# The last norm of a two-model chain, done by token halves inside the last products

### What is the reference?

```python
def sq_relu_mlp(h, w1, w2):
    return jnp.square(jax.nn.relu(h @ w1)) @ w2

def rmsnorm(x, g):
    xf = x.astype(jnp.float32)
    y = xf * lax.rsqrt(jnp.mean(xf * xf, axis=-1, keepdims=True) + RMS_EPS)
    return (y * g.astype(jnp.float32)).astype(x.dtype)

# second_block, last lines:
        h = h + sq_relu_mlp(rmsnorm(h, norm_mlp_g[i]), mlp_w1[i], mlp_w2[i]).astype(h.dtype)
    return rmsnorm(h, final_norm_g)
```

### What does the change do?

In the fourth round the last two pairs are done in a new order: b11, t2, t3, b21, t4 of pair 2 and then of pair 3, which ends the first half of the tokens with product 23, and then t1 of both and b22 of both, which ends the second half with product 27. Chunks are turned by token halves (sixteen groups of four transposes, through four PSUM banks), as they are; the squares are taken by ScalarE from the turned chunks in PSUM, four instructions of 128x128 for a half, each with its sum along the features written to a column (the last half alone is squared in one instruction and summed by VectorE). The norm's weights come as a row on all partitions, by a DMA in the first round, and VectorE multiplies by them where it copies a half out of PSUM. The root is taken for each half of the tokens; tiles 0 to 3 are scaled by VectorE while products 25 to 27 run, tiles 4 to 6 by VectorE and tile 7 by ScalarE at the end. GpSimd's sum, the 32 matmuls, ScalarE's multiplication by the weights and the load of the weights as columns are gone.

```diff
-        last_square = nc.alloc_sbuf_tensor_at("last_square", [P, S], F32, offset=tail0 + 12 * KB)
-        last_sum = nc.alloc_sbuf_tensor_at("last_square_sum", [P, S], F32, offset=inv.manual_sbuf_range[0])
-        inv_col = nc.alloc_sbuf_tensor_at("inv_rms_by_token", [P, TT], F32, offset=tail0 + 16 * KB)
+        last_square = nc.alloc_sbuf_tensor_at("last_square", [P, 4, P], F32, offset=tail0 + 12 * KB)
+        last_gain = nc.alloc_sbuf_tensor_at("last_gain_row", [P, KC, P], F32, offset=inv.manual_sbuf_range[0])
+        row_squares = nc.alloc_sbuf_tensor_at("row_squares_by_chunk", [P, TT, KC], F32, offset=tail0 + 16 * KB)
+        row_square = nc.alloc_sbuf_tensor_at("row_squares", [P, TT], F32, offset=tail0 + 16 * KB + 256)
+        inv_col = nc.alloc_sbuf_tensor_at("inv_rms_by_token", [P, TT], F32, offset=tail0 + 16 * KB + 288)
...
-        LAST_ORDER = (0, 4, 1, 5, 2, 6, 7, 3)
-        def down_bank(j, x):
+        DOWN_LAST = DOWN[:14] + [(j, x) for j in (2, 3) for x in ("b11", "t2", "t3", "b21", "t4")] + [(j, x) for x in ("t1", "b22") for j in (2, 3)]
+        LAST_AT = {y: n for n, y in enumerate(y for y in DOWN_LAST if y[1] != "b11")}
+        TURNS = {14: [(0, 0)], 15: [(4, 0)], 16: [(1, 0)], 17: [(5, 0)], 18: [(0, 1)], 19: [(2, 0)], 20: [(6, 0)], 21: [(4, 1)],
+                 22: [(1, 1), (5, 1)], 23: [(3, 0)], 24: [(7, 0)], 25: [(6, 1)], 26: [(7, 1)], 27: [(2, 1)], 28: [(3, 1)]}
+        TURN_AT = {y: n for n, y in enumerate(y for q in sorted(TURNS) for y in TURNS[q])}
+        def last_product(c, h):
+
+            return c % 4, (("b21", "b22"), ("t4", "t1"))[c // 4][h]
+        def down_list(kind):
+            return (DOWN_LAST, LAST_AT) if kind == "last" else (DOWN, TAKEN_AT)
+        def down_bank(j, x, kind="mid"):
+            if kind == "last" and j == 3 and x in ("t1", "b22"):
+                return DOWN_BANK["b11"]
             return 4 * (j == 1) + DOWN_BANK[x]
...
+                if g == 0:
+                    sp.dma_start(last_gain[:, :, :].rearrange("p k n -> p (k n)"), t["final_norm_g_2"].partition_broadcast(P)).then_inc(last_gain_landed, 16)
+            for by, n, c in ((out_by_dve, 1, 0), (out_by_dve, 2, 1), (out_by_dve, 3, 2), (out_by_dve, 4, 3),
+                             (out_by_dve, 5, 4), (out_by_act, 1, 7), (out_by_dve, 6, 5), (out_by_dve, 7, 6)):
...
-            sum_squares(last_chunk, last_squared, last_summed, last_sum, [last_square])
...
-            def turn_chunk(i):
-
-                c = LAST_ORDER[i]
-                pe.wait_ge(last_scaled, i + 1)
-                if i >= 2:
-                    pe.wait_ge(last_copied, i - 1)
-                for t in range(TT):
-                    last = pe.transpose(psum[:, 4 + 2 * (i % 2) + t // 4, (t % 4) * P:(t % 4) * P + P], hacc_o[:, c, t * P:t * P + P], ident[:, :])
+            def turn_half(c, h):
+
+                e = TURN_AT[c, h]
+                pe.wait_ge(down_taken, taken.value(LAST_AT[last_product(c, h)] + 1))
+                if e == 0:
+                    pe.wait_ge(down_taken, taken.value(LAST_AT[1, "b22"] + 1))
+                if e >= 4:
+                    pe.wait_ge(last_copied, e - 3)
+                for t in range(4):
+                    last = pe.transpose(psum[:, 4 + e % 4, t * P:t * P + P], hacc_o[:, c, (4 * h + t) * P:(4 * h + t + 1) * P], ident[:, :])
                 last.then_inc(last_turned, 1)
...
-                turn_at = {16: 0, 17: 1, 20: 2, 21: 3, 24: 4, 25: 5} if kind == "last" else {}
-                for q, (j, x) in enumerate(DOWN):
+                products, taken_at = down_list(kind)
...
                     elif x in ("b11", "t3", "t1"):
-                        if kind != "first" or j != 1:
+                        if kind == "last" and (j, x) == (3, "t1"):
+                            wait_taken(3, "b21")
+                        elif kind == "last" and (j, x) == (2, "t1"):
+                            wait_taken(0, "b22")
+                        elif kind != "first" or j != 1:
...
                     for k in range(4):
+                        if kind == "last" and q == N_DOWN - 1 and k == 2:
+                            for y in TURNS[q]:
+                                turn_half(*y)
...
-                    if q in turn_at:
-                        if turn_at[q] == 1:
-                            pe.wait_ge(down_taken, taken.value(TAKEN_AT[1, "b22"] + 1))
-                        turn_chunk(turn_at[q])
+                    for y in TURNS.get(q, ()) if kind == "last" and q < N_DOWN - 1 else ():
+                        turn_half(*y)
...
-            turn_chunk(6)
-            for part, x in enumerate((last_sum, last_square)):
-                pe.wait_ge(*((last_squared, KC) if part else (last_summed, KC)))
-                for c in range(TT):
-                    last = pe.matmul(psum[:, MEAN_BANK, c:c + 1], x[:, c * P:c * P + P], mean_of[:, 0:1], start=(part == c == 0), stop=(part == 1), skip_group_check=True)
-            last.then_inc(last_mean, 1)
-            turn_chunk(7)
...
-            def last_chunk_scaled(i):
-                c = LAST_ORDER[i]
-                act.wait_ge(last_chunk, i + 1)
-                act.wait_ge(last_summed, i + 1)
-                act.activation(last_square[:, :], hacc_o[:, c, :], ACT.Square).then_inc(last_squared, 1)
-                act.activation(hacc_o[:, c, :], hacc_o[:, c, :], ACT.Copy, scale=gains[:, 5, c:c + 1]).then_inc(last_scaled, 1)
+            def square_half(c, h):
+
+                e = TURN_AT[c, h]
+                act.wait_ge(last_turned, e + 1)
+                if e:
+                    act.wait_ge(last_squared, e)
+                bank = psum[:, 4 + e % 4, :]
+                if (c, h) == (3, 1):
+                    act.activation(last_square[:, :, :].rearrange("p t n -> p (t n)"), bank, ACT.Square).then_inc(last_squared, 1)
+                    return
+                for t in range(4):
+                    ins = act.activation(last_square[:, t, :], bank[:, t * P:t * P + P], ACT.Square, accum_out=row_squares[:, 4 * h + t, c:c + 1])
+                ins.then_inc(last_squared, 1)
+            def last_norm(h):
+                ts = slice(4 * h, 4 * h + 4)
+                act.wait_ge(last_summed, 1 + 2 * h)
+                act.activation(inv_col[:, ts], row_square[:, ts], ACT.Ln, bias=eps_col[:, 0:1], scale=1.0 / D).then_inc(last_root, 1)
+                act.wait_ge(last_root, 2 * h + 1)
+                act.activation(inv_col[:, ts], inv_col[:, ts], ACT.Exp, scale=-0.5).then_inc(last_root, 1)
...
-                    if q in scale_at:
-                        last_chunk_scaled(scale_at[q])
+                        down_weights_hi(q + LEAD, kind == "first", products)
+                    if kind == "last" and q == 26:
+                        last_norm(0)
+                    for y in TURNS.get(q - 1, ()) if kind == "last" else ():
+                        square_half(*y)
...
-            last_chunk_scaled(6)
-            last_chunk_scaled(7)
-            act.wait_ge(last_mean, 1)
-            act.activation(inv_col[:, :], psum[:, MEAN_BANK, 0:TT], ACT.Ln, bias=eps_col[:, 0:1]).then_inc(last_root, 1)
-            act.wait_ge(last_root, 1)
-            act.activation(inv_col[:, :], inv_col[:, :], ACT.Exp, scale=-0.5).then_inc(last_root, 1)
-            act.wait_ge(last_root, 2)
-            act.wait_ge(last_copied, KC)
-            for t in range(5, TT):
-                act.activation(out_nat[:, t, :].rearrange("p (k n) -> p k n", k=KC), hacc_o[:, :, t * P:t * P + P], ACT.Copy, scale=inv_col[:, t:t + 1]).then_inc(out_by_act, 1)
+            for q in (27, 28):
+                for y in TURNS[q]:
+                    square_half(*y)
+            last_norm(1)
+            act.wait_ge(last_root, 4)
+            act.wait_ge(last_copied, 16)
+            t = TT - 1
+            act.activation(out_nat[:, t, :].rearrange("p (k n) -> p k n", k=KC), hacc_o[:, :, t * P:t * P + P], ACT.Copy, scale=inv_col[:, t:t + 1]).then_inc(out_by_act, 1)
...
-            def copy_turned(i):
-
-                c, b = LAST_ORDER[i], 4 + 2 * (i % 2)
-                dve.wait_ge(last_turned, i + 1)
-                dve.tensor_copy(hacc_o[:, c, :], psum[:, b:b + 2, :].rearrange("p b n -> p (b n)")).then_inc(last_copied, 1)
-            def take_product(q):
-
-                j, x = DOWN[q]
+            def copy_turned(c, h):
+
+                e = TURN_AT[c, h]
+                dve.wait_ge(last_squared, e + 1)
+                dst = hacc_o[:, c, h * HALF:h * HALF + HALF].rearrange("p (t n) -> p t n", n=P)
+                dve.tensor_tensor(dst, psum[:, 4 + e % 4, :].rearrange("p (t n) -> p t n", n=P), last_gain[:, c:c + 1, :].to_broadcast([P, 4, P]), ALU.mult).then_inc(last_copied, 1)
+            def sum_rows(h):
+
+                ts = slice(4 * h, 4 * h + 4)
+                if h:
+                    dve.wait_ge(last_squared, 16)
```

(135 more changed lines are left out.)

### What does the profiler show before the change?

How to read it: one execution, slowest core, us unless ns; L and a number is a source line. 1 busy time by engine, 2 the same in 40 slices (tenths; PEclk the granted TensorE clock), 3 DMA queues, 4 the chain that set the end, 5 groups by cost and what they waited for, 6 DMA issues and landing times.

```text
span 3140.2 us, 41151 instructions
## 1 busy us (share of the span) xinstructions
PE 3054.4 (97%) x14594; PEld 2491.2 (79%) x14594; DVE 1886.1 (60%) x2257; ACT 1110.5 (35%) x1502; POOL 598.6 (19%) x1031
## 2 busy tenths in 40 slices
PE   8999999999999999998998899999999999989997
PEld 6888888878888888886886788888887788878886
DVE  6545454557677676776337455555555566666666
ACT  4111111245445454454134344444433222222223
POOL 1000000024444344443043222222202000000002
PEclk9999999999999999999999999999999999999998
DMA  3111111131111011114311211111121556597771
GB/s 102 54 42 53 41 53 43 45 101 34 47 33 53 27 53 47 33 47 138 110 48 36 91 37 37 37 37 37 37 76 54 177 192 231 191 362 243 245 245 70
DMA packets 336227, 285.48 MB, mean 91 GB/s; under 512 B 80776, under 2 KB 283528, under 8 KB 335888
## 3 DMA queue, kind: packets, MB, share of 16 engines
q1 hardware_dynamic: 336144, 284.38, 28.9%
HBM read 203.57 MB, written 80.77 MB: 91 GB/s over the span
## 4 chain that ended last, share of the span: by engine, by line
PE 91%; DVE 3%; issue 2%; ACT 1%; POOL 1%; DMA 1%; SPq 0%; DVEq 0%; POOLq 0%; ACTq 0%
PE banks L852 12%; PE banks L854 12%; PE banks L853 12%; PE banks L955 9%; PE banks L956 9%; PE banks L957 9%; PE banks L1355 3%; PE banks L1357 3%; PE banks L1356 3%; PE banks L985 2%; PE banks L1133 1%; PE banks L1215 1%; PE banks L1208 1%; PE banks L998 1%; PE banks L1000 1%
## 5 line engine op out<-in xcount | busy, mean ns | idle before, releaser
L955 PE MATMUL banks<-state_a_hi,weights_hi 128*128 128x512 f32 x1352 | 577.6, 427 | 1.1 <-DVE projection_staged L1941 1.1
L956 PE MATMUL banks<-state_a_lo,weights_hi 128*128 128x512 f32 x1352 | 534.0, 395 | 0.0
L957 PE MATMUL banks<-state_a_hi,weights_lo 128*128 128x512 f32 x1352 | 533.8, 395 | 0.0
L1392 ACT ACTIVATE weights_hi<-weights_raw 128x1024 fp32r<-128x1024 f32 x194 | 204.5, 1054 | 574.7 <-PE banks L854 489.7
L1798 DVE TENSOR_TENSOR weights_lo<-weights_raw,weights_hi 128x1024 fp32r<-128x1024 f32 x194 | 261.3, 1347 | 135.4 <-ACT weights_hi L1392 132.9
L957 PEld LDWEIGHTS banks<-state_a_hi,weights_lo 128*128 128x128 f32 x1352 | 254.3, 188 | 60.5
L955 PEld LDWEIGHTS banks<-state_a_hi,weights_hi 128*128 128x128 f32 x1352 | 256.1, 189 | 44.0 <-issue 2.6
L956 PEld LDWEIGHTS banks<-state_a_lo,weights_hi 128*128 128x128 f32 x1352 | 256.4, 190 | 39.2 <-issue 2.6
L1925 DVE TENSOR_TENSOR_SCAN stick_left<-stick_left,eps_column 128x128 f32<-128x128 f32 (+1 forms) x192 | 243.4, 1268 | 39.3 <-POOL beta L701 33.4
L852 PE MATMUL banks<-state_a_hi,weights_hi 128*128 128x512 f32 x648 | 256.7, 396 | 2.3 <-DVE stream_again L2177 1.5
L854 PE MATMUL banks<-state_a_hi,weights_lo 128*128 128x512 f32 x648 | 256.3, 395 | 0.0
(11 more groups left out here) (387 smaller groups left out, 5982.0 us busy)
## 6 DMA issues: line engine op xcount, KB each, us to landing
relu_blocks_dram<-relu_sums_staged SPq DMA_DIRECT2D x16, 2048.0 KB, 10.0
weights_raw<-in_mlp_w_dram SPq DMA_DIRECT2D x48, 512.0 KB, 5.1
relu_blocks_dram<-relu_blocks_staged SPq DMA_DIRECT2D x16, 1536.0 KB, 6.0
weights_raw<-in_gdn_w_in_dram SPq DMA_DIRECT2D x33, 512.0 KB, 4.1
weights_raw<-in_pool_w_in_dram SPq DMA_DIRECT2D x32, 512.0 KB, 3.8
weights_raw<-in_sb_w_in_dram SPq DMA_DIRECT2D x32, 512.0 KB, 4.2
relu_b<-relu_blocks_dram SPq DMA_DIRECT2D x16, 1024.0 KB, 10.7
state_b_hi<-relu_blocks_dram SPq DMA_DIRECT2D x16, 1024.0 KB, 14.3
```

The costliest lines, as they stand in the source:

```text
L955: pe.matmul(psum[:, bank, :], whi, hi, start=(k == 0), stop=False)
L956: pe.matmul(psum[:, bank, :], whi, lo, start=False, stop=False)
L957: last = pe.matmul(psum[:, bank, :], wlo, hi, start=False, stop=(k == end - 1))
L1392: act.activation(w_hi[slot][:, :], raw[slot][:, :], ACT.Copy).then_inc(weights_hi, 1)
```

### How long did it take before?

| what | value |
|---|---|
| median of 3 runs | 3143.57 us (3140.71 to 3145.73) |
| the profiled execution's own time | 3141.96 us |
| its span in the profile | 3140.2 us, granted clock of TensorE 0.988 |
| TensorE (PE) busy | 3054.4 us, 97% |
| VectorE (DVE) busy | 1886.1 us, 60% |
| ScalarE (ACT) busy | 1110.5 us, 35% |
| GpSimd (POOL) busy | 598.6 us, 19% |
| chain that ended last, by engine | PE 91%, DVE 3%, issue 2%, ACT 1%, POOL 1%, DMA 1% |
| busy from 3110 to 3120 us | PE 9.51, DVE 5.07, ACT 2.43, POOL 2.37 us |
| busy from 3120 to 3130 us | PE 6.02, DVE 4.49, ACT 4.87, POOL 0.00 us |
| busy from 3130 us to the end, 10.2 us | PE 0.00, DVE 0.72, ACT 0.60 us; DMA 93%, 369 GB/s |

### What was expected?

TensorE was taken to set the pace until the last product, then a chain of small steps and the store. 10 us saved at the end, 1.2 given back, 4 to 5 gained earlier: about 13, so 3130.5 us, range 3125 to 3137.

### Faster or slower?

Run time stayed within half a per cent, down by 0.26%.

The kernel takes 3132.93 us after the change (median of 8 runs, 3131.58 to 3134.59) against 3141.77 us before (median of 8 runs beside them, 3138.84 to 3145.73). The ratio is 0.9974 with a 95% interval of 0.9965 to 0.9982: 5.7 to 11.0 us faster.

A forecast was written before the change was run, and what follows sets the result against it.

The forecast's parts named there:

- 10 at the end: Behind the last product: 12 us in place of 22 to the end of the span, 10 saved.
- 1.2 for more turning between the products: Between the last products: three more half chunks turned on TensorE give back about 1.2 us of the gain.
- a wait of TensorE that GpSimd's sums caused: Between the last products: without GpSimd's sums most of TensorE's 2.88 us wait and slow restart go, 4 to 5 us.
- The chain behind the last product: Behind product 27: take 0.8, turn 0.7, square 0.7, sum 1.0, root 0.8, copy and first scaled tile 1.0; some 5 us.
- the late store: At the end: four tiles need about half of the 12.1 us store plus a landing, 6.5 to 7 us.
- two VectorE passes for 1.5 us each: Between the last products: VectorE's two 128x512 passes took 1.5 us each, laid to GpSimd's sums beside them.
- Its measure of an undisturbed pass: VectorE away from GpSimd's sums: a pass over twice the columns took 0.68 us, the comparison for the slowed passes.
- the gain between the products: Between the last products: 4 to 5 us from leaving out GpSimd's sums, against about 1.2 given back for turning.
- the way to no gain: Between products: ScalarE's 128x128 squares at 491 ns or more hold TensorE back about 1 us per product, 14 products; 3144 us.

### Why was the prediction right, and where a term was off?

The prediction gave 3130.5 us, a gain of 13 us: 10 at the end, less 1.2 for more turning between the products, plus 4 to 5 from a wait of TensorE that GpSimd's sums caused. The measured gain is 8.8 us by the medians (5.7 to 11.0 by the interval), from 3141.77 to 3132.93 us: faster, as forecast, and inside the range of 3125 to 3137. Later runs of the kernel before have lower medians (3139.76 and 3140.10 us), so the gain may be nearer 7 than 9.

The main cause is the end of the kernel, in two halves of about equal size. Half of the output is now stored under the last products, so what follows the first late store lasts 6.96 us where the store of everything had lasted 12.10; with the stores held back until the fifth tile is scaled and all else kept, the kernel took 3137.94 us, 5.0 more, and the late part was 12.2 us again. And the norm between the last product and that store takes 4.46 us where GpSimd's last sum, 32 matmuls, the root and the last turned chunk had taken 10.05. The two give 10.7 us; the prediction said 10. The norm's half is read from the traces: with the stores held back the time was only 1.8 us below that of the kernel before (interval from 5.0 us faster to 0.9 slower); in its trace product 14 starts 1.0 us later than in the kernel before, of which the last point below tells more.

- The chain behind the last product was forecast step by step at about 5 us and measured 4.46; the late store at 6.5 to 7 and measured 6.96. Both durations came from the trace before, by scaling what was seen there.
- That GpSimd's sums held back VectorE, and VectorE TensorE, was right: with the sums left out of the kernel before, two of its passes fell from 3.02 to 1.29 us together and one from 2.89 to 0.69, TensorE's wait of 2.88 us went, and products 14 to 27 fell from 48.86 to 44.15 us, which is the 4 to 5 us forecast for it (that kernel's output lacks the squares). The Trainium skill, page "SBUF — State Buffer", section "SBUF: two separate sides", says that a VectorE operation with two SBUF inputs and a GpSimd operation that reads SBUF take a shared pair of ports as an exclusive lock, the loser blocked for the whole instruction. The trace agrees: the VectorE pass that ran beside a GpSimd sum of 2.79 us took 2.89 us.
- The evidence that the prediction gave for this was weaker than it looked, and that it pointed the right way was in part luck. It took two VectorE passes for 1.5 us each, but that is the mean of one of 2.42 us, beside a GpSimd sum, and one of 0.68 us. Its measure of an undisturbed pass, 0.68 us, came from another operation, a scaling of 1024 columns from one input; that an undisturbed pass of 512 columns from two inputs takes 0.69 us too stood in none of its rows.
- The step that failed is the gain between the products: a wait that the change makes was put at nothing. Products 14 to 27 went from 48.86 to 47.62 us, 1.2 us, where the sum of the forecast (4 to 5 less 1.2 for turning) would be 3 to 4. The change asks for its first turned half behind product 14, while VectorE is still to take product 13; TensorE waits 1.72 us there, which before could not show, since the first turn came behind product 16. With that first turn moved behind product 15, the wait is gone and products 14 to 27 take 45.65 us in place of 47.62. So 4.7 us are gained by leaving out the sums, 1.5 are given back by the rest of the change between the products (45.65 against 44.15; the forecast of 1.2 was for turning alone), and 2.0 by the new wait. The wait can cost more: in the kernel after the change with the tile of norm weights left as long as before, it was 2.18 us, TensorE's granted clock behind it was 0.50 (its lower level, 1.2 GHz) for over 2 us, and the products took 49.57 us; behind the wait of 1.72 us the clock had stayed at 1.00. The prediction counted the wait that the change removes and did not look for one that it makes.
- What had been named as the way to no gain, that ScalarE's squares of 128x128 cost 491 ns and more each and hold TensorE back, did not come about: with the read of the sum they follow one another every 0.25 us, a half chunk in about 1 us, and TensorE waited for none of them.
- The new norm with the old order of products, where nothing can be stored early, took 3137.47 us, the same as with the stores held back (3137.94 us): the order is worth the early store, and no more by the times.
- In the profiles product 14 starts 2 us later after the change, and 1.9 us of that is there when the first down round begins, ahead of all that the change rewrote but a load at the start. With the tile of norm weights left as long as before, that round began at 2823.02 us, against 2822.80 in the two kernels with the tile at its old length and 2823.87 to 2825.49 in the four with the shorter one. That speaks for the place of the tiles behind it; the times (ratios 0.9968 and 0.9974 to the kernel before, with intervals that overlap) do not settle it, and it stays open. The prediction had no such term.

### What carries over to other kernels?

When the last thing a kernel does is a long store, order the last products so that a part of the output is final early, and read the worth from the store itself: here 5 us for half of 4 MB. Price the steps behind the last product one by one, and for each wait that a change removes, look also at which new wait its first new instruction brings: a consumer placed two products earlier than before met its producer's lateness for 1.7 us. GpSimd work beside a busy VectorE is not free: leaving it out shortened the last products by 4.7 us here, though it was VectorE, not GpSimd, that TensorE waited for there. And a change that makes a tile shorter moves all tiles behind it: a move by 32 bytes the other way was worth over five times the change here, as the next part shows.

### What was not expected of the hardware?

Giving a small tile in the kernel before one more column, unused, which moves all tiles behind it by 32 bytes and changes nothing else, made it 47 us faster (3093.47 us against 3140.10, ratio 0.9842 with an interval of 0.9828 to 0.9855). In the up product of the MLP, matmuls of the state by the large weights follow each other every 0.2267 us in place of 0.2333, at a granted clock of 1.00 in both. By the addresses in the program the large weight tiles start at a multiple of 128 bytes in all kernels and stay there, and the tile state_a_hi starts 96 bytes past one before, 64 past one after the change, and exactly at one in the shifted kernel (the other state tiles move with it). So the pace may hang on where the state tile starts, or on how the two operands of a matmul lie to each other; neither is shown. In the kernel after the change, 32 bytes the other way, the same matmuls kept the slow pace. Which of the two counts, and why, was not tried. The gain is over five times that of the change studied here.
